# Gated attention with the first pair's states in other banks, the latent sums split around them, and the output norm ahead of the latent copies

**Profiler page.** The page is one execution under the profiler, slowest core; times in us unless marked ns, Lnnn a source line. Parts: engine busy times, 40 slices in busy tenths (PEclk is TensorE's granted clock), DMA queues, the critical chain, the costliest instruction groups (busy, mean ns, idle before and its releaser), DMA issues. The chain is left out here.

```text
span 2696.3 us, 42769 instructions
## 1 busy us (share of the span) xinstructions
PE 2560.0 (95%) x17332; PEld 2391.5 (89%) x17332; DVE 1541.4 (57%) x2668; ACT 1071.5 (40%) x1816; POOL 389.6 (14%) x162
## 2 busy tenths in 40 slices
PE   5999999999898999999999999999998898999997
PEld 2899999999786889999989999999987688999996
DVE  3755736434854673664667466376257538647374
ACT  3532424332554442442454234244335526425252
POOL 0020020423111002011110201113411010110202
PEclk7999999999899999999999999999999999999998
DMA  6343423322330233332424334222215111312222
GB/s 254 119 139 111 143 93 140 118 84 71 107 114 24 87 141 110 135 135 95 145 102 146 120 112 147 100 89 91 87 40 175 46 48 48 102 56 95 79 79 86
DMA packets 81761, 283.89 MB, mean 105 GB/s; under 512 B 10048, under 2 KB 13024, under 8 KB 80928
## 3 DMA queue, kind: packets, MB, share of 16 engines
q1 hardware_dynamic: 75168, 263.81, 28.3%
q10 hardware_dynamic: 6400, 17.37, 2.1%
HBM read 274.69 MB, written 6.46 MB: 104 GB/s over the span
## 5 line engine op out<-in xcount | busy, mean ns | idle before, releaser
L1104 PE MATMUL bank<-t_hi,w_hi 128*128 128x320 f32 x2400 | 753.0, 314 | 16.6 <-ACT g L684 9.0
L1106 PE MATMUL bank<-t_hi,w_lo 128*128 128x320 f32 x2400 | 741.6, 309 | 0.0
L1105 PE MATMUL bank<-t_lo,w_hi 128*128 128x320 f32 x2400 | 741.0, 309 | 0.0
L506 POOL TENSOR_TENSOR w_lo<-raw,w_hi 128x1024 fp32r<-128x1024 f32 x158 | 389.4, 2469 | 2269.9 <-ACT w_hi L525 2269.9
L1104 PEld LDWEIGHTS bank<-t_hi,w_hi 128*128 128x128 f32 x2400 | 450.5, 188 | 74.2 <-issue 72.6
L1105 PEld LDWEIGHTS bank<-t_lo,w_hi 128*128 128x128 f32 x2400 | 451.0, 188 | 0.0
L1106 PEld LDWEIGHTS bank<-t_hi,w_lo 128*128 128x128 f32 x2400 | 451.0, 188 | 0.0
L1062 PE MATMUL bank<-h_hi,w_hi 128*128 128x320 f32 x1408 | 436.3, 310 | 2.3 <-DVE h_lo L1996 1.9
L1064 PE MATMUL bank<-h_hi,w_lo 128*128 128x320 f32 x1408 | 435.1, 309 | 0.0
L1063 PE MATMUL bank<-h_lo,w_hi 128*128 128x320 f32 x1408 | 435.0, 309 | 0.0
L525 ACT CAST w_hi<-raw 128x1024 fp32r<-128x1024 f32 x176 | 183.8, 1049 | 342.1 <-PE bank L1064 321.5
(11 more groups left out here) (279 smaller groups left out, 4122.0 us busy)
## 6 DMA issues: line engine op xcount, KB each, us to landing
raw<-in_wmain SPq DMA_DIRECT2D x336, 512.0 KB, 3.6
araw<-in_wada SPq DMA_DIRECT2D x144, 512.0 KB, 4.4
x<-in_xT SPq DMA_DIRECT2D x1, 2560.0 KB, 14.8
pk_t<-in_pastkT SPq DMA_DIRECT2D x10, 256.0 KB, 3.9
pv<-in_pastv SPq DMA_DIRECT2D x10, 256.0 KB, 4.7
y<-y_sb SPq DMA_DIRECT2D x1, 2560.0 KB, 7.5
s_s<-in_s ACTq DMA_DIRECT2D x4, 512.0 KB, 5.0
uk_t<-in_ukT ACTq DMA_DIRECT2D x2, 1024.0 KB, 6.4
```

What stands on the lines that cost most here:

```text
L506: pool.tensor_tensor(w_lo[slot][:], raw[slot % 2][:].rearrange("p (c m) -> p c m", m=P), w_hi[slot][:].bitcast(F32), ALU.subtract).then_in ...
L1104: pe.matmul(out, hi, t_hi[i][:, c, :], start=first and c == 0, stop=False, skip_group_check=True)
L1105: pe.matmul(out, hi, t_lo[i][:, c, :], start=False, stop=False, skip_group_check=True)
L1106: mm = pe.matmul(out, lo, t_hi[i][:, c, :], start=False, stop=(c == 3), skip_group_check=True)
```

**Starting point.**

| | before |
|---|---|
| time, median of 3 runs | 2697.23 us (2696.93 to 2698.13) |
| profiled execution's own time | 2698.09 us |
| its span in the profile | 2696.3 us |
| TensorE matmul busy | 2560.0 us, 95% |
| VectorE busy | 1541.4 us, 57% |
| ScalarE busy | 1071.5 us, 40% |
| GpSimd busy | 389.6 us, 14% |

**Task.**

```python
# gated attention, per block of 64 frames
b = cumsum(logg)
att = einsum('bhtk,bhsk,bhtsk->bhts', q, k, decay)
o = einsum('bhts,bhsv->bhtv', att, v) + einsum('bhtk,bhkv->bhtv', q * exp(b), s0)
s1 = exp(b_last) * s0 + einsum('bhsk,bhsv->bhkv', k * exp(b_last - b), v)
o = rmsnorm(o, norm_g) * silu(gog)
# latent attention, ahead of its up-projections
q = rmsnorm(cq, qnorm_g) @ w_uq
ckv = rmsnorm(ckv_raw, kvnorm_g)
```

**Modification.** The states of pair 0 go to banks 0 and 5 (those of the transposed keys and of the sample scores) in place of 1 and 2. TensorE sums the squares of two latent chunks, does these states, and then sums the other three; the sample streams' part of the states becomes a function of its own and comes after the output of pair 0. ScalarE copies the transposed keys of pair 0 after two latent squares, squares the output of pair 0 inside `key_exps(1)`, and casts `c_hi` and feeds two weight units (`feed(16)`, `feed(17)`) only after the norm of pair 0's output and the key copies of pair 1. VectorE carries pair 0 ahead of the latent products, and puts `gla_finish(0)` and `gla_scores(1)` ahead of the five subtractions that make `qn_lo` and `c_lo`. The scores of pair 1 on TensorE wait for an earlier signal of pair 0's carry.

```diff
@@ -407,7 +407,7 @@
             return PL if p == 0 else 0
 
         OSPAN = ((0, 512), (512, 1024), (1024, 1280))
-        GLA_BANKS = (dict(A=4, AS=5, KT=0, KTS=(7, 0), DS=(1, 2), DSS=(3, 6), O=(4, 5, 7), ST=(1, 2, 3)),
+        GLA_BANKS = (dict(A=4, AS=5, KT=0, KTS=(7, 0), DS=(0, 5), DSS=(3, 6), O=(4, 5, 7), ST=(1, 2, 3)),
                      dict(A=0, AS=6, KT=1, KTS=(4, 0), DS=(2, 3), DSS=(1, 4), O=(5, 7, 0), ST=(2, 3, 6)))
         QBANKS = ((1, 4), (2, 3), (6, 5), (7, 0)) * 2
         SBANKS, TBANKS = (6, 5, 2, 3), (7, 0)
@@ -775,9 +775,11 @@
                     dec.wait(act, l, 3 * j)
                     exp_decay(k_dec[:], k_dec[:])
 
-                def key_exps(j):
+                def key_exps(j, ahead=None):
                     dec.wait(act, l, 3 * j + 1)
                     exp_decay(k_sub[:], k_sub[:])
+                    if ahead:
+                        ahead()
                     dec.wait(act, l, 3 * j + 2)
                     exp_decay(k_dec[:], k_dec[:])
 
@@ -828,7 +830,8 @@
                 feed(U_CKV - 1)
 
                 act.wait_ge(wslot_free, mixw(l) + U_CKV + 1 + 5)
-                for c in range(QL + KL):
+
+                def latent_square(c):
                     if c < QL:
                         cq_out.wait(act, l, 5)
                         src = cq[:, c, :]
@@ -840,6 +843,29 @@
                     elif c == 4:
                         lat_mm.wait(act, l, 1)
                     lsq.send(act.activation(lat_sq[c % 2][:], src, ACT.Square))
+
+                def block_keys(j):
+
+                    kdt_mm.wait(act, l, 2 * j)
+                    zeroed.wait(act, l, 0)
+                    if j:
+                        ds_mm.wait(act, l, 1)
+                    src = bank[GLA_BANKS[j]["KT"]][:, :].rearrange("p (t k) -> p t k", k=P)
+                    kdt_out.send(act.copy(kd_t[0:CH, :, 0, :], src[0:CH]))
+                    kdt_out.send(act.copy(kd_t[CH:P, :, 1, :], src[CH:P]))
+
+                def out_squares(j):
+                    for i, (c0, c1) in enumerate(OSPAN):
+                        o_mm.wait(act, l, 3 * j + i)
+                        if j:
+                            gla_fin.wait(act, l, i)
+                        osq.send(act.activation(o_sq[:, c0:c1], bank[GLA_BANKS[j]["O"][i]][:, 0:c1 - c0], ACT.Square))
+
+                for c in range(2):
+                    latent_square(c)
+                block_keys(0)
+                for c in range(2, QL + KL):
+                    latent_square(c)
                 for i in range(4):
                     b = bank[(1, 2, 3, 6)[i]][:, 0:HALF]
                     lat_mm.wait(act, l, i)
@@ -848,44 +874,25 @@
                     b = bank[(1, 2, 3, 6)[i]][:, 0:HALF]
                     lrs.wait(act, l, i)
                     lrs.send(act.activation(b, b, ACT.Exp, scale=-0.5))
-
-                def block_keys(j):
-
-                    kdt_mm.wait(act, l, 2 * j)
-                    zeroed.wait(act, l, 0)
-                    if j:
-                        ds_mm.wait(act, l, 1)
-                    src = bank[GLA_BANKS[j]["KT"]][:, :].rearrange("p (t k) -> p t k", k=P)
-                    kdt_out.send(act.copy(kd_t[0:CH, :, 0, :], src[0:CH]))
-                    kdt_out.send(act.copy(kd_t[CH:P, :, 1, :], src[CH:P]))
-
-                def out_squares(j):
-                    for i, (c0, c1) in enumerate(OSPAN):
-                        o_mm.wait(act, l, 3 * j + i)
-                        if j:
-                            gla_fin.wait(act, l, i)
-                        osq.send(act.activation(o_sq[:, c0:c1], bank[GLA_BANKS[j]["O"][i]][:, 0:c1 - c0], ACT.Square))
-
-                block_keys(0)
                 query_exps(1)
-                key_exps(1)
-                out_squares(0)
-                feed(16)
-                feed(17)
+                key_exps(1, ahead=lambda: out_squares(0))
                 for c in range(QL):
                     lat_n.wait(act, l, 2 * c + 1)
                     chi_out.send(act.copy(qn_hi[:, c, :], cq[:, c, :]))
-                for c in range(KL):
-                    lat_n.wait(act, l, 6 + 2 * c + 1)
-                    chi_out.send(act.copy(c_hi[:, c, :], ckv[:, c, :]))
-                clo.wait(act, l, 2)
-                act.dma_start(uk_t[:], ukT[bass.ds(l, 1)].rearrange("l r h c -> (l r) h c")).then_inc(uk_in, 16)
-                lat_n.wait(act, l, 9)
-                act.dma_start(ckv_out[bass.ds(l, 1)].rearrange("l p c n -> (l p) c n"), ckv[:]).then_inc(kv_st, 16)
                 for j in range(2):
                     g = GLA_BANKS[j]
                     if j:
+                        for c in range(KL):
+                            lat_n.wait(act, l, 6 + 2 * c + 1)
+                            chi_out.send(act.copy(c_hi[:, c, :], ckv[:, c, :]))
                         block_keys(1)
+                        feed(16)
+                        feed(17)
+                        clo.wait(act, l, 2)
+                        act.dma_start(uk_t[:], ukT[bass.ds(l, 1)].rearrange("l r h c -> (l r) h c")).then_inc(uk_in, 16)
+                        lat_n.wait(act, l, 9)
+                        act.dma_start(ckv_out[bass.ds(l, 1)].rearrange("l p c n -> (l p) c n"), ckv[:])\
+                            .then_inc(kv_st, 16)
                         out_squares(1)
                     for i, (c0, c1) in enumerate(OSPAN):
                         ost_mm.wait(act, l, 3 * j + i)
@@ -1335,7 +1342,7 @@
                         cq_out.wait(pe, l, 4)
                     else:
                         kdt_out.wait(pe, l, 1)
-                        ds_out.wait(pe, l, 3)
+                        ds_out.wait(pe, l, 0)
                     for n in range(NCH):
                         for i in range(NSUB):
                             ln = SUB * (i + 1)
@@ -1346,6 +1353,8 @@
                             t0 = n * CH + i * SUB
                             mm = pe.matmul(dst, k_sub[:, at:at + ln], q_sub[:, :, t0:t0 + SUB], start=True, stop=True)
                     att_mm.send(mm)
+                    if j:
+                        ds_out.wait(pe, l, 3)
                     att_mm.send(pe.matmul(bank[b["AS"]][:, 0:2 * P], k_sub[:, KHAT[NSUB]:KHAT[NSUB] + P],
                                           q_sub[:, :, SEQ:NT], start=True, stop=True))
 
@@ -1370,10 +1379,10 @@
                     kdt_out.wait(pe, l, 2 * j + 1)
                     gv_out.wait(pe, l, 4)
                     for q in range(2):
-                        if j == 0:
-                            lat_n.wait(pe, l, (4, 5)[q])
-                        else:
+                        if j:
                             orn.wait(pe, l, (1, 2)[q])
+                        elif q == 1:
+                            att_out.wait(pe, l, 1)
                         for n in range(4 * q, 4 * q + 4):
                             for hh in range(2):
                                 h = 2 * j + hh
@@ -1381,6 +1390,9 @@
                                                kd_t[:, n // 2, n % 2, GK * hh:GK * hh + GK],
                                                v_g[:, n // 2, h * GV:(h + 1) * GV], start=True, stop=True)
                         ds_mm.send(mm)
+
+                def gla_sample_states(j):
+                    b = GLA_BANKS[j]
                     kds_out.wait(pe, l, j)
                     for q in range(2):
                         if j == 0:
@@ -1450,7 +1462,7 @@
                 gla_att(0)
                 gla_keys(0)
 
-                for c in range(QL + KL):
+                def latent_stats(c):
                     lsq.wait(pe, l, c)
                     if c == 0:
                         ckv_ev.wait(pe, l, 3)
@@ -1461,12 +1473,19 @@
                             lat_mm.send(mm)
                     if c < 2:
                         lat_mm_sq.send(mm)
+
+                for c in range(2):
+                    latent_stats(c)
                 gla_states(0)
+                for c in range(2, QL + KL):
+                    latent_stats(c)
                 gla_out(0)
+                gla_sample_states(0)
                 gla_stats(0)
                 gla_att(1)
                 gla_keys(1)
                 gla_states(1)
+                gla_sample_states(1)
                 gla_out(1)
                 gla_stats(1)
 
@@ -2220,6 +2239,7 @@
                 ckv_ev.last(dve, l)
                 gla_scores(0)
                 decays_in(1)
+                gla_carry(0)
 
                 lsq.wait(dve, l, 4)
                 for c in range(QL + KL):
@@ -2230,10 +2250,12 @@
                         lat_n.send(dve.scalar_tensor_tensor(out=t, in0=t, scalar=gain[:, 3 + c:4 + c],
                                                             in1=bank[(1, 2, 3, 6)[i]][:, 0:HALF],
                                                             op0=ALU.mult, op1=ALU.mult))
-                gla_carry(0)
                 decays_out(1)
                 sample_states(0)
                 block_queries(1)
```

(23 more changed lines are left out.)

**Predicted.** It took VectorE, through pair 1's carry, to bound the stretch: 3.1 (block queries freed) + 1.7 (idle before the norm's product) - 3.5 (holding) is 1.3 us per layer, 2.6 for two, giving 2694.6 us, range 2687.5 to 2698.5.

**Effect.** Run time stayed within half a per cent, down by 0.25%.

The kernel with the change takes 2691.06 us (median of 8 runs, 2688.57 to 2691.78) against 2697.09 us before (8 runs): a ratio of 0.9975, 95% interval 0.9964 to 0.9985, so 6.0 us less. The profiled execution took 2691.78 us with a span of 2689.9 us; that of the kernel before took 2698.09 us.

A forecast was written before the change was run, and what follows sets the result against it.

The forecast's parts named there:

- Both waits go.: TensorE per layer: waits of 3.5 us for latent products before pair 0's states and 3.9 us for output norm before pair 1's keys vanish.
- Part of TensorE's first gain turns into a wait of some 3 us for the sample states.: TensorE after pair 1's decays: some of the time gained returns as a wait of some 3 us for sample states.
- The decays of pair 1 end about where they did, so I count nothing there.: Pair 1's decays: early pair 0 states offset by later latent sums and products, so no gain or loss counted.
- The stretch ends with VectorE, through the carry.: End of the stretch: pair 1's output needs VectorE's carry, starting at 714.83 us, so savings are followed on VectorE.
- The block queries are freed from GpSimd, which gives back 3.1 us.: VectorE after the sample states: copy of 1.16 us and first product of 2.98 fall to about 0.2 and 0.8.
- GpSimd's two operations hold the five subtractions, 3.5 us.: VectorE ahead of the carry: two GpSimd operations (4.70 us) start with the low-part subtractions (3.8 us), holding them 3.5 us.
- The alternative of 2687.6 us: VectorE's five subtractions not held by GpSimd: gain of 4.8 us per layer, time 2687.6 us.
- The slower case of 2699 us: Later latent products delay pair 1's decays and sample states 2 us per layer, holding stays: some 1 us per layer more than before.

**Why the prediction was right in its direction and wrong in its steps.**

The forecast was 2694.6 us with a range of 2687.5 to 2698.5; the kernel took 2691.06 us, 6.0 us less than before where 2.6 was forecast. By the medians that is 0.22% (0.15 to 0.36% by the interval of the ratio), just past the 0.2% below which the forecast put a chance of 0.67. That the time fell inside the range is in part luck: of the sum's terms, 3.1 us of gain went into slack and 3.5 us of holding did not occur, and VectorE came 1.9 us earlier where the sum had nothing. The main cause of the outcome is the order of VectorE's and ScalarE's lists: pair 0's output norm and pair 1's scores go ahead of the five latent subtractions. The norm's first product starts 28.3 us after pair 0's first score, and started 38.8 us after it before. With that order alone, and the two weight units fed (cast by ScalarE, then worked on by GpSimd) late enough to stay clear of the subtractions, the kernel took 2690.06 us against 2697.0 before: the gain of the whole change, without its early states.

- **"Both waits go."** Right: the 3.5 us for the latent products and the 3.9 us for the norm are no longer in the list of waits.
- **"Part of TensorE's first gain turns into a wait of some 3 us for the sample states."** Right, and it was worse than that. The wait was 3.01 us, and pair 1's scores behind it took 5.9 us in place of 4.45, since the granted clock fell to its lower level, 0.5 (1.2 GHz), some 2 us after TensorE had resumed. With the early states of pair 0 and the split latent sums kept, and the norm, the casts and the feeds back in their old order, the kernel took 2697.18 us, no gain at all.
- **"The decays of pair 1 end about where they did, so I count nothing there."** Off by a size that mattered for VectorE. Counted from pair 0's first score the decays end at 23.9 us and not 25.0, and the sample states behind them at 26.3 and not 28.2. So VectorE, and TensorE's scores of pair 1, came 1.9 us earlier per layer; TensorE lost it again at half clock: its keys of pair 1 are done 34.6 us after pair 0's first score, and 33.8 us in the kernel with the new order alone.
- **"The stretch ends with VectorE, through the carry."** This is the step that failed. Before the change VectorE did bind there, but not by the carry: the sample streams' part of pair 1's states waited 0.43 us for VectorE's masked keys (`kd_s`), and the output followed it without a wait. The carry binds where GpSimd holds the subtractions: there TensorE waited 3.2 to 3.5 us for it. In the changed kernel the carry starts 5.6 us earlier against pair 0's first score, and TensorE's own states of pair 1 end last: they wait 3.34 us for ScalarE's key copies, which come behind four DMA issues (1.8 us) and two casts (1.35 us) in ScalarE's list. With the key copies put first that wait was 1.06 us and the kernel took 2687.20 us. I had no term for ScalarE in the sum.
- **"The block queries are freed from GpSimd, which gives back 3.1 us."** They are freed (the first product takes 0.81 us in place of 2.98), but it was worth next to nothing: with the whole change and only the feeds put back to where they ran before, the product took 2.98 us again and the kernel 2691.49 us. Against pair 0's first score the carry started 1.7 us later in layer 0 and pair 1's output no later: the time went into slack that VectorE had by then.
- **"GpSimd's two operations hold the five subtractions, 3.5 us."** The mechanism is real and the size was somewhat low (4.3 and 4.2 us in the two kernels below), but it did not happen in this kernel. The subtractions began at 705.38 us and took 3.84 us, and GpSimd began at 708.64 us. Counted from pair 0's first score that is 35.8 and 39.1 us. I had them start together, because I left out ScalarE's DMA issues, the first of which waits for pair 1's scores, and behind which its casts and feeds come: with the scores at half clock that issue came 7.2 us after they began, and 5.2 us in the kernel with the new order alone, at full clock. In that kernel, with the feeds where the change has them, the subtractions began at 36.9 us and GpSimd at 38.8; the last two subtractions took 5.87 us in place of 1.55, and the kernel took 2697.27 us. With the feeds put squarely on the subtractions, these took 8.1 us in place of 3.84, and a kernel of 2687.20 us became one of 2699.05 us; 8.5 of these 11.9 us lie in the gated attention. The Trainium skill, SBUF — State Buffer, under "Who interferes with whom", says that a VectorE instruction with two SBUF inputs contends with a GpSimd instruction that reads SBUF, and that the order of issue decides which of them blocks. These runs agree: behind GpSimd's operations the last two subtractions took 5.87 us in place of 1.55.
- **The alternative of 2687.6 us "if the subtractions aren't held"** had the case that came about, with 4.8 us per layer. The stretch from pair 0's first scores to pair 1's output won 4.3 us per layer, 8.6 in all, and the time 6.0 (4.0 to 9.7 by the interval). The closeness of 4.3 to 4.8 is no confirmation: 3.1 of the 4.8 is the term that the slack took.
- **The slower case of 2699 us** is 0.7 us per layer by its own terms (2.0 less 1.3), so 2698.6 us, and neither part of it came: the decays ended earlier, and nothing was held.

So the two halves don't add. Early states alone gave 0.0 us of time and 3.1 us in the stretches of the two layers, the new order alone 0.0 and 2.1, both 6.0 and 8.6. The early states move the subtractions about 1.1 us ahead and the feeds a little back, which takes the new order just clear of GpSimd. Moving the feeds behind ScalarE's wait for the third subtraction does the same.

Open: the stretches account for 8.6 us and the time shows 6.0. Between the two profiled executions some 2.2 us lie outside the stretches, on code that is the same: layer 0's first score comes 0.4 us later, 1.0 lies between the layers and 0.7 behind layer 1. The granted clock differs there: over the 20 us that begin 120 us behind layer 0's first query projection it was 1.00 before and 0.91 after. All the kernels tried but the one with the key copies first show 2 to 4 us less in the time than in their stretches, so this may be a cost of the change and not chance, and it isn't settled.

**What to carry to other kernels.**

Where three or four engines each work a list in order, trace the chain through every engine to the end of the stretch, the DMA issues in an engine's list included: each took 0.3 to 0.5 us of ScalarE's time here. Know where each GpSimd operation falls against VectorE's products of two SBUF tensors before reordering; two feeds moved by 2.5 us decided between a gain of 7 us and none. And test the parts apart: here the new order with later feeds took 2690.06 us and the whole change 2691.06, so the early states could be left out.

**What the runs showed of the hardware.**

- The hold works both ways. Two GpSimd operations that took 4.70 us in the kernel before took 6.44 us with the change and the feeds put back, where they began beside VectorE's key product and sample states, and 5.67 us on the subtractions.
- A wait costs TensorE more than its length. After 2.9 us without a matmul the granted clock was still 1.00 for the next 2 us, then 0.50 from about 697.7 us until past 711 us, though TensorE was busy with pair 1's scores and keys for all of 697.2 to 704.2 us. Pair 1's 64 score matmuls took 4.45 us where only 0.33 us of waiting lay ahead of them, and 5.9 to 6.8 us in every kernel with a wait of 3.0 us there. The Trainium skill, TensorE: Matmul & The Clock Gate, under "What's actually happening", gives the two levels as 1.2 and 2.4 GHz; the granted clock here shows these two.
